# Reordering the end of attention: gate blocks before the last values, three output-projection blocks side by side, masked products before y tiles

## The diff under test

In chunks whose attention has fewer steps than there are gate blocks left (the last three chunks), the last step now computes gate block 6 ahead of the values of the last pair but one, and block 7 ahead of the values of the last pair, where they followed them. Block 7 gets PSUM bank 1 there. The output projection after attention begins with three blocks side by side in all chunks but the first. GpSimd makes a step's masked products ahead of its y tiles, and ScalarE rounds y tiles behind the step's exponentials and copies, in every chunk. The parts of the diff stand in the order: tables, GpSimd, ScalarE, TensorE.

```diff
+O_WIDE = 3
...
+def ahead_of_values(g, i):
+
+    last = len(entries_of(g)) - 1
+    return i == last and PRE[g] + last + 1 < KT
...
         elif _kind == "g":
-            BANK[_g, _c], _turn = BANK_GATE, 2
+            spare = _m == KT - 1 and ahead_of_values(_g, len(entries_of(_g)) - 1)
+            BANK[_g, _c], _turn = 1 if spare else BANK_GATE, 2
...
             def attention(g):
                 steps = entries_of(g)
                 for i in range(last_step(g) + 1):
-                    for t in tiles_in(g, i):
-                        y_value(g, "y1", KT + t, t)
-                    for t in tiles_in(g, i):
-                        y_low(g, "y1", t, Alo, Ahi)
                     if i < len(steps) and steps[i] != "samples":
                         for u in (2 * steps[i], 2 * steps[i] + 1):
                             keep_old(g, u)
                         for u in (2 * steps[i] + 4, 2 * steps[i] + 5):
                             if u < units_of(g):
                                 set_sink(g, u)
+                    for t in tiles_in(g, i):
+                        y_value(g, "y1", KT + t, t)
+                    for t in tiles_in(g, i):
+                        y_low(g, "y1", t, Alo, Ahi)
...
                     if i == n and steps[-1] != "samples":
                         o_tiles(g, steps[-1])
-                    for t in tiles_in(g, i):
-                        y_high(g, "y1", t, Ahi)
...
                     if after is not None and after != "samples":
                         unit_exps(g, 2 * after + 1)
+                    for t in tiles_in(g, i):
+                        y_high(g, "y1", t, Ahi)
...
+                    if ahead_of_values(g, i):
+                        project(g, G1 + PRE[g] + i, Bhi, Blo, None)
                     if i:
                         if steps[i - 1] == "samples":
                             sample_values(g)
...
                     else:
                         for u in (2 * e, 2 * e + 1):
                             unit_turn(g, u)
-                    if PRE[g] + i < KT:
+                    if ahead_of_values(g, i):
+                        project(g, G1 + PRE[g] + i + 1, Bhi, Blo, None)
+                    elif PRE[g] + i < KT:
                         project(g, G1 + PRE[g] + i, Bhi, Blo, None)
                 pair_values(g, steps[-1])
-                for j in range(PRE[g] + len(steps), KT):
-                    project(g, G1 + j, Bhi, Blo, None)
...
                         a, b, o = (Bhi, Blo, "y0") if kind == "O" else (Ahi, Alo, "y1")
+                        wide = O_WIDE if kind == "o" and g else 2
                         if m == 0:
 
                             for k0, k1 in ((0, KT - 2), (KT - 2, KT)):
                                 project(g, c, a, b, lo[o], k0, k1)
-                                project(g, c + 1, a, b, None, k0, k1)
-                        if m > 1:
+                                for n in range(1, wide):
+                                    project(g, c + n, a, b, None, k0, k1)
+                        if m >= wide:
                             project(g, c, a, b, None)
```

More of the change, by code:

```diff
@@ L144 @@
     assert units_of(_g) % 2 == 0
+    assert PRE[_g] + len(entries_of(_g)) + ahead_of_values(_g, len(entries_of(_g)) - 1) >= KT
     for _j in range(3, KT):
```

## The computation

```python
def _mixer_b(u, kbuf, vbuf, w_in, sinks, w_out):
    Bn, T, _ = u.shape
    proj = u @ w_in
    q = proj[..., :Q_W].reshape(Bn, T, N_KV, GROUP, HEAD_DIM)
    k = proj[..., Q_W:Q_W + KV_W].reshape(Bn, T, N_KV, HEAD_DIM)
    v = proj[..., Q_W + KV_W:Q_W + 2 * KV_W].reshape(Bn, T, N_KV, HEAD_DIM)
    gate = proj[..., Q_W + 2 * KV_W:]
    ...
        o = _sink_attention(qb, band(kb), band(vb), dist, valid[:, None, None], sink, slopes)
    ...
    o = o.reshape(Bn, T, Q_W).astype(u.dtype)
    return (o * jax.nn.silu(gate)) @ w_out, new_k, new_v
```

## Baseline

| | |
|---|---|
| median of three executions | 1931.52 us (1930.17 to 1933.92) |
| profiled execution, time and span | 1930.97 us, 1928.8 us |
| TensorE matmul busy | 1879.0 us (97%) |
| VectorE / ScalarE / GpSimd busy | 1070.6 / 894.0 / 656.8 us (56 / 46 / 34%) |
| granted TensorE clock, mean | 0.994 |
| line 1412 (projections) in the chain that ended last | 65% of the span |

### One profiled run, no edit

The page is one execution under the profiler, slowest core; times in us unless marked ns, Lnnn a source line. Parts: engine busy times, 40 slices in busy tenths (PEclk is TensorE's granted clock), DMA queues, the critical chain, the costliest instruction groups (busy, mean ns, idle before and its releaser), DMA issues.

```text
span 1928.8 us, 27516 instructions
## 1 busy us (share of the span) xinstructions
PE 1879.0 (97%) x10558; PEld 1716.4 (89%) x10558; DVE 1070.6 (56%) x1889; ACT 894.0 (46%) x1771; POOL 656.8 (34%) x604
## 2 busy tenths in 40 slices
PE   7989999999999999999999999999999999999997
PEld 5767887787989998899999989999998999999897
DVE  7975426645883426457843554693346459443734
ACT  6764435545663224346632353573225347432632
POOL 0136666767122123521211252222125222212531
PEclk9999999999999999999999999999999999999999
DMA  6667885478675764466767537776763676677355
GB/s 236 237 237 279 303 297 197 135 281 275 253 275 208 261 240 155 165 230 252 271 235 280 206 126 267 267 271 235 279 227 114 241 276 243 256 270 249 129 210 183
DMA packets 110481, 451.01 MB, mean 234 GB/s; under 512 B 14836, under 2 KB 55060, under 8 KB 66324
## 3 DMA queue, kind: packets, MB, share of 16 engines
q1 hardware_dynamic: 110352, 449.25, 64.5%
HBM read 362.69 MB, written 86.52 MB: 233 GB/s over the span
## 4 chain that ended last, share of the span: by engine, by line
PE 72%; DVE 13%; ACT 8%; issue 3%; DMA 2%; POOL 2%; DVEq 0%; SPq 0%; POOLq 0%; ACTq 0%
PE psum L1412 65%; ACT scores L875 2%; DVE conv_out L1085 2%; PE psum L1512 2%; PE psum L1480 1%; DMA w_stage<-w_big 1%; DVE gate_tanh L1137 1%; PE psum L1451 1%; DVE inv_rms L1054 1%; DVE lru_or_o L1118 1%; PE psum L1494 1%; DVE resid L1154 1%; DVE gate_i L1102 1%; DVE gate_half L1127 1%; PE psum L1424 1%
## 5 line engine op out<-in xcount | busy, mean ns | idle before, releaser
L1412 PE MATMUL psum<-b_hi,w_split 128*128 128x384 f32 (+2 forms) x2880 | 801.3, 353 | 8.8 <-POOL w_split L646 2.7
L1412 PE MATMUL psum<-a_hi,w_split 128*128 128x384 f32 (+2 forms) x2560 | 722.2, 356 | 9.0 <-DVE a_lo L1048 5.7
L1412 PEld LDWEIGHTS psum<-b_hi,w_split 128*128 128x128 f32 x2880 | 531.2, 188 | 41.1 <-POOL b_lo L676 4.2
L1412 PEld LDWEIGHTS psum<-a_hi,w_split 128*128 128x128 f32 x2560 | 472.0, 188 | 42.0 <-issue 8.8
L1412 PE MATMUL psum<-b_lo,w_split 128*128 128x384 f32 (+2 forms) x1440 | 503.1, 349 | 0.0
L1412 PE MATMUL psum<-a_lo,w_split 128*128 128x384 f32 (+2 forms) x1280 | 447.5, 350 | 0.0
L655 POOL TENSOR_TENSOR square_sum<-square_sum,square 128x384 f32<-128x384 f32 (+2 forms) x139 | 155.2, 1116 | 420.0 <-ACT square L811 420.0
L1412 PEld LDWEIGHTS psum<-b_lo,w_split 128*128 128x128 f32 x1440 | 271.6, 189 | 12.0 <-issue 0.4
L1412 PEld LDWEIGHTS psum<-a_lo,w_split 128*128 128x128 f32 x1280 | 241.4, 189 | 17.8 <-issue 4.2
L665 POOL TENSOR_TENSOR gate_tanh<-gate_tanh,lru_or_o 128x384 f32<-128x384 f32 (+1 forms) x80 | 88.7, 1113 | 327.6 <-DVE gate_tanh L1137 327.1
L811 ACT ACTIVATE square<-resid 128x384 f32<-128x384 f32 (+2 forms) x140 | 77.4, 553 | 257.2 <-DVE resid L1323 167.1
(11 more groups left out here) (176 smaller groups left out, 2374.4 us busy)
## 6 DMA issues: line engine op xcount, KB each, us to landing
w_split<-w_cache SPq DMA_DIRECT2D x272, 1024.0 KB, 4.8
w_cache<-w_split SPq DMA_DIRECT2D x68, 1024.0 KB, 6.7
w_stage<-w_big SPq DMA_DIRECT2D x68, 512.0 KB, 5.3
w_split<-w_cache_small SPq DMA_DIRECT2D x64, 256.0 KB, 4.4
x_stage<-x SPq DMA_DIRECT2D x32, 192.0 KB, 5.6
resid<-x SPq DMA_DIRECT2D x4, 1536.0 KB, 9.9
y_out<-resid SPq DMA_DIRECT2D x3, 1536.0 KB, 10.4
w_cache_small<-w_split SPq DMA_DIRECT2D x16, 256.0 KB, 6.3
```

What stands on the lines that cost most here:

```text
L1412: ins = nc.tensor.matmul(bank(g, c), W[:, s, w, k, :], x[:, k, 0:tt], start=(k == 0 and n == 0), stop=(k == nk - 1 and n == 2))
```

## A guess before measuring

TensorE was taken to bound the kernel, busy 1879.0 of 1928.8 us, so only idle time could be won. The terms 5.5 - 2.4 + 2.2 + 1.3 = 6.6 us, taken as 6, gave 1925.5 us, range 1921.5 to 1930.5.

## Timing with the edit

Run time went up by 1.9%.

The changed kernel takes 1968.78 us (1967.98 to 1971.94) where the kernel before takes 1932.72 in the same comparison: the ratio is 1.0188, 95% interval 1.0173 to 1.0202. It is slower by 36 us.

The account below looks back on a forecast made before the run.

Parts of the forecast that it names:

- one now stands ahead of either values, so the stall of about 1.8 us goes: Last step of the last three chunks: a 4.4 us gate block hides the masked products, saving 5.5 us in all.
- half of 2.7 us: First chunk: masked products come earlier on GpSimd, so half of two values stalls put down to issue was counted, 1.3 us.
- the sum: Gains and losses at the ends of attention, all on TensorE: 5.5 - 2.4 + 2.2 + 1.3 = 6.6 us, taken as 6.
- the second chunk's wait for y: Second chunk's first output projection: the third block's 18 matmuls, 3.3 us, cover the 2.2 us wait for low halves of y.
- The new wait behind the last values: Last three chunks: the output projection wants y tile 5 too early, 0.8 us each, 2.4 us back.
- The stalls on the masked products: Last three chunks, last step: values wait about 1.8 us for masked products; removing this three times gains 5.5 us.
- 5.5 - 2.4 + 2.2: Masked-product stalls gone, less new waits for y tile 5 (both last three chunks), plus the second chunk's covered y wait, us.
- 1.3 us from the new order: First chunk: gain from earlier masked products, where only the order on GpSimd and ScalarE changes.
- The outcome named as the strongest on the other side: Late y tiles make the projection wait 4 us more in each of five chunks: 1941 us; slower was given 0.07.

## Afterwards

### Why the prediction was wrong

**The main cause.** The change forecast at 1925.5 us took 1968.78. It moved gate block 6 (24 matmuls of the gate's projection) to a point where its PSUM bank is still held by block 5, and at the same time it made VectorE's read of that bank later. TensorE stood 7.3 us ahead of that block in each of the last three chunks, and its granted clock then fell to half. In all, waits for the gate's read rose from 1.0 to 32.4 us. With block 6 in a free bank and the old order on the other engines, the rest of the change took 1926.10 us.

**The step that failed first: "one now stands ahead of either values, so the stall of about 1.8 us goes".** A gate block put ahead of the attention values was to hide the masked products that the values wait for. The prediction asked whether the block is long enough for that, and not whether it may start. In the trace of before, TensorE begins to wait for the masked products of the last chunk at 1826.26 - 1.83 = 1824.43, but VectorE's read of block 5 (line 1127) runs from 1827.47 to 1828.02:

```profile
1827.47 0.55 DVE L1127 SCALAR_TENSOR_TENSOR gate_half<-psum,inv_rms 128x384 f32<-128x384 f32 x1
```

The early block had to wait 3.6 us by rows that were there to be read. Measured with the early blocks alone: 3.7 us. The Trainium skill (PSUM — Partial Sum Buffer, Summary: rules for kernel authors) says that while PSUM is being read matmuls should target a different bank. Semaphores keep the two apart here, and the price of one bank is the wait: with block 6 in another bank the kernel went from 1968.78 to 1943.46 us.

**The second failed step: the new order was taken as nearly free.** The order is that GpSimd makes the masked products ahead of the y products, and ScalarE the high halves of y behind the exponentials. The prediction counted half of 2.7 us as a gain in the first chunk and nothing elsewhere. That gain came (the values' wait there fell from 2.7 to 1.3 us), but the wait for the gate's read rose from 1.0 to 4.2 us in the same chunk. Alone, the order cost 22 us (1953.82). It put the masked products ahead of the y products on GpSimd, and y's high halves stayed ahead of the tanh on ScalarE. So the tanh, VectorE's SiLU behind it and VectorE's read of the next gate block all moved back, in every chunk. This is shown by cutting the link: with a fourth tanh buffer the tanh could go ahead of the high halves, the wait for the gate's read vanished, and the new order alone took 1926.50 us instead of 1953.82.

**The two are more than their sum.** From the 1926.10 us of the kernel without either, the order alone adds 17.4 us, the bank alone 16.3, and both 42.7. With both, the read that block 6 waits for is itself late, 7.3 us of stall instead of 3.8.

**What the sum left out: the clock.** In the changed kernel the granted clock is 0.50 from 1858 to 1866 us, at and behind the stall, and block 6 takes 6.75 us where block 7, at full clock, takes 4.17. Filling the stall with 40 matmuls whose result nobody reads brought block 6 down to 4.43 us; the kernel, which did more work, took 1964.31 us, a gain that its interval does not clear of noise. The Trainium skill (TensorE: Matmul & The Clock Gate, HAM oscillation — how this bites in real kernels) describes idling (there in waits for DMA) that throttles the array, so that each next tile starts at half rate; the trace agrees. Stalls of 3.5 to 3.8 us, in the kernels with the old order or with the fourth buffer alone, were followed by blocks of 5.71 to 7.24 us, so the longer stall did not cost more at this point.

**What held.** Three blocks side by side cut the second chunk's wait for y from 2.2 to 0.6 us, and alone made the kernel a little faster (ratio 0.9986). They were worth more beside the early gate blocks in the old order: with two blocks side by side that kernel took 1954.28 us, with three 1942.36. The new wait behind the last values was put at 0.8 us a chunk and measured at 0.5. The stalls on the masked products did go from the last three chunks. With block 6 in a free bank and the old order these terms came out: 5.5 - 2.4 + 2.2 = 5.3 us forecast, 5.75 us measured (1931.85 to 1926.10). That this is near the 1925.5 us forecast for the whole change is in part luck, as that forecast had 1.3 us from the new order, which this kernel leaves out. The outcome named as the strongest on the other side was that late y tiles hold up the output projection, for 1941 us. It had the late y tiles right, but their cost in the projection was 2.0 us in all; it fell on the gate's bank.

### What to carry to other kernels

Before moving an instruction to an earlier place, list all that it waits for at that place, its output buffer first, and read from the old trace when the buffer's last reader ends. An order that is changed on one in-order engine moves everything behind it there, so follow the one instruction in its queue that feeds the bottleneck (here a tanh of 0.5 us). Price a stall of TensorE of some microseconds at more than its length: here stalls of 3.5 to 7.3 us were followed by a block of 5.71 to 7.24 us that takes 4.4 us at full clock, 1.3 to 2.8 us more.

### What was not expected of the hardware

The granted clock also fell where TensorE had no idle time on record. In the second chunk's sample step 32 matmuls of 32 columns come in two rows of 16. The rows and the windows around the second one, first in the fastest kernel (the whole change with block 6 in a free bank and a fourth tanh buffer):

```profile
739.05 1.97 PE L1571 MATMUL psum<-probs_t,vs 128*128 128x32 f32 x16
...
741.59 3.62 PE L1571 MATMUL psum<-probs_t,vs 128*128 128x32 f32 x16
...
740.00:744.00 4.00, 4.00 (x26) 0.70 0.44 174
744.00:748.00 4.00, 4.00 (x19) 0.50 0.01 2
```

Then in the kernel before:

```profile
743.27 1.97 PE L1554 MATMUL psum<-probs_t,vs 128*128 128x32 f32 x16
...
745.81 1.97 PE L1554 MATMUL psum<-probs_t,vs 128*128 128x32 f32 x16
...
744.00:748.00 4.00, 4.00 (x34) 1.00 0.48 195
748.00:752.00 4.00, 4.00 (x19) 0.60 0.00 2
```

All four windows are busy 4.00 of 4 us. In the fastest kernel the clock fell while the second row ran, which took 3.62 us instead of 1.97; in the kernel before it fell just behind that row. So both kernels meet the fall, a few microseconds apart in their work. A second place lies behind the samples' scores: from 716 to 724 us the fastest kernel has a mean granted clock of 0.61, while the kernel with the new order and the fourth buffer alone stays at 1.00 in that step. Such places make up most of the 6.5 us by which the matmuls of the fastest kernel ran longer than that one's (an estimate: 8 us at 0.61 are 3.1 us lost, and the 12 us from 740 at 0.57 instead of 0.72 are 1.8).

The difference need not belong to the kernels: over six executions of the fastest kernel the mean granted clock goes from 0.995 (1922.46 us) to 0.991 (1926.80 us). So a few microseconds between two single profiles may be the clock and not the change. Why it falls there was not tried and stays open.
